# Norm sums at two layer boundaries on TensorE column groups, with the norms as columns

**Profile.** How to read it: one execution, slowest core, us unless ns; L and a number is a source line. 1 busy time by engine, 2 the same in 40 slices (tenths; PEclk the granted TensorE clock), 3 DMA queues, 4 the chain that set the end, 5 groups by cost and what they waited for, 6 DMA issues and landing times.

```text
span 1431.0 us, 20879 instructions
## 1 busy us (share of the span) xinstructions
PE 1374.4 (96%) x8316; PEld 1162.7 (81%) x8316; DVE 936.4 (65%) x1688; ACT 686.8 (48%) x1190; POOL 41.6 (3%) x50
## 2 busy tenths in 40 slices
PE   6999999999999999989999999988999999999998
PEld 3676677778888887669789899987889989888878
DVE  6564664876333434398876787657877777888556
ACT  5434554134322232545455454455556746666445
POOL 0000000000000000200000000010000002000001
PEclk9999999999999999999999999998999999999999
DMA  9431351254322233513234455544543345555552
GB/s 366 169 103 59 139 197 48 71 176 144 103 90 101 91 106 104 193 59 104 88 119 133 155 174 191 180 163 137 191 133 119 104 149 175 192 191 192 198 170 74
DMA packets 57937, 202.21 MB, mean 141 GB/s; under 512 B 6288, under 2 KB 9680, under 8 KB 57840
## 3 DMA queue, kind: packets, MB, share of 16 engines
q1 hardware_dynamic: 55712, 194.27, 40.1%
q0 software_dynamic: 1760, 6.12, 1.3%
q10 hardware_dynamic: 368, 0.48, 0.1%
HBM read 199.80 MB, written 1.05 MB: 140 GB/s over the span
## 4 chain that ended last, share of the span: by engine, by line
PE 83%; DVE 10%; ACT 3%; DMA 2%; issue 1%; SPq 0%; DVEq 0%; ACTq 0%
PE gemm_bank L417 16%; PE gemm_bank L418 15%; PE gemm_bank L419 15%; PE misc_bank L417 4%; PE misc_bank L418 4%; PE misc_bank L419 4%; PE misc_bank L428 3%; PE gemm_bank L428 3%; DVE wlo L1711 2%; PE gemm_bank L573 1%; PE misc_bank L429 1%; PE gemm_bank L429 1%; PE misc_bank L573 1%; PE misc_bank L857 1%; PE gemm_bank L506 1%; PE misc_bank L816 1%
## 5 line engine op out<-in xcount | busy, mean ns | idle before, releaser
L1711 DVE TENSOR_TENSOR wlo<-raw,whi 128x1024 fp32r<-128x1024 f32 x316 | 383.1, 1223 | 74.6 <-ACT whi L1194 71.2
L1194 ACT ACTIVATE whi<-raw 128x1024 fp32r<-128x1024 f32 x316 | 332.6, 1055 | 163.3 <-PE gemm_bank L419 95.9
L417 PE MATMUL gemm_bank<-halves,wlo 128*128 128x256 f32 (+1 forms) x1152 | 376.4, 327 | 16.9 <-DVE halves L2244 4.2
L418 PE MATMUL gemm_bank<-halves,whi 128*128 128x256 f32 (+1 forms) x1152 | 361.4, 314 | 0.0
L419 PE MATMUL gemm_bank<-halves,whi 128*128 128x256 f32 (+1 forms) x1152 | 361.1, 313 | 0.0
L417 PEld LDWEIGHTS gemm_bank<-halves,wlo 128*128 128x128 f32 x1152 | 223.5, 194 | 40.6 <-issue 17.3
L419 PEld LDWEIGHTS gemm_bank<-halves,whi 128*128 128x128 f32 x1152 | 223.9, 194 | 12.0
L418 PEld LDWEIGHTS gemm_bank<-halves,whi 128*128 128x128 f32 x1152 | 224.2, 195 | 11.1 <-issue 0.7
L417 PE MATMUL gemm_bank<-arena_r,wlo 128*128 128x512 f32 (+1 forms) x320 | 108.4, 339 | 0.9 <-DVE wlo L1711 0.9
L419 PE MATMUL gemm_bank<-arena_r,whi 128*128 128x512 f32 (+1 forms) x320 | 107.8, 337 | 0.0
L418 PE MATMUL gemm_bank<-arena_r,whi 128*128 128x512 f32 (+1 forms) x320 | 107.8, 337 | 0.0
(11 more groups left out here) (417 smaller groups left out, 2261.5 us busy)
## 6 DMA issues: line engine op xcount, KB each, us to landing
raw<-in_stream SPq DMA_DIRECT2D x348, 512.0 KB, 3.3
arena<-in_stream SPq DMA_DIRECT2D x16, 512.0 KB, 12.6
x<-in_x SPq DMA_DIRECT2D x1, 1024.0 KB, 6.5
x<-in_ctx SPq DMA_DIRECT2D x1, 1024.0 KB, 9.4
y<-in_hy_decay POOLq DMA_DIRECT2D x2, 512.0 KB, 4.2
arena<-in_gm_ws POOLq DMA_DIRECT2D x2, 512.0 KB, 6.5
const_b<-in_const_b POOLq DMA_DIRECT2D x1, 635.0 KB, 6.3
y<-in_hy_w POOLq DMA_DIRECT2D x2, 256.0 KB, 3.7
```

What stands on the lines that cost most here:

```text
L417: mm(out, w_lo, r_hi, start=first, stop=False)
L418: mm(out, w_hi, r_lo, start=False, stop=False)
L1194: act.activation(self.whi[:, t % SPLIT, :], self.raw_tile(t), ACT.Copy).then_inc(*self.mark("tile_hi", "tile_hi", t))
L1711: dve.tensor_tensor(self.wlo[:, t % SPLIT, :], self.raw_tile(t), self.whi[:, t % SPLIT, :].bitcast(F32), ALU.subtract).then_inc(*self.mark ...
```

**Starting point.**

| | before |
|---|---|
| median of the timed runs | 1434.44 us |
| the profiled execution | 1432.28 us |
| its span, first to last instruction | 1431.0 us |
| granted TensorE clock, mean over the span | 0.987 |
| TensorE matmul busy | 1374.4 us (96%) |
| VectorE busy | 936.4 us (65%) |
| ScalarE busy | 686.8 us (48%) |
| GpSimd busy | 41.6 us (3%) |

**Computes.**

```python
def rms_norm(x, g):
    xf = x.astype(jnp.float32)
    y = xf * lax.rsqrt(jnp.mean(xf * xf, axis=-1, keepdims=True) + EPS)
    return (y * g.astype(jnp.float32)).astype(x.dtype)

def first_block(...):
    for l in range(DEPTH):                       # DEPTH = 2
        h = rms_norm(x, norm_pre[l]) * (1.0 + sc[:, None]) + sh[:, None]
        hc = rms_norm(xc, norm_pre[l]) * (1.0 + scc) + shc
        z = h @ w_in[l]
        zc = hc @ (w_in[l][:, :COL_Q] if last else w_in[l])
        ...
        out = merge_branches(z, (y_a, y_b, y_c), w_branch[l], w_out[l])
        x_new = x + gt[:, None] * rms_norm(out, norm_post[l])
        if not last:
            ...
            xc = xc + gtc * rms_norm(outc, norm_post[l])
        x = x_new

def second_block(x, ...):
        proj = rms_norm_2(x, g_mix[i]) @ w_in[i]
        ...
```

**Modification.** In each output tile ScalarE now writes the branch first and then the square, VectorE multiplies the branch by x and by itself, and TensorE sums the three products over the partitions in three groups of 32 columns of the array, one tile behind (`pe_norm_sum`). After the last tile the three rows are turned into columns, one token on a partition, so that roots and reciprocals work on 2 or 4 columns. The mean square of the new x is put together from the sums and the old x's own mean square (`energy`, for layer 0 from `pe_input_energy` near the start), and each norm is spread back over the partitions by two matmuls. `dve_cross_rows` then goes through the k tiles once a side: branch scaled, new x, h and its low half; behind layer 1 GpSimd adds x. Layer 1 turns its queries (rope 4 to 7) before its keys, the spectrum is made in two halves, the cosines and sines for the second block are made in the later gate tiles, four tiles instead of two go behind the second boundary feature by feature (`pe_last_quad`), and `head_spread`, `ck_w2` and `cv_w2` are loaded in layer 1. `dve_last_sum` and `dve_last_lo` are `dve_cross_sum` and `dve_cross_lo` with the gain `g_mix` and no shift.

```diff
-CROSS_SUMS = (18, 20, 22, 24, 25, 27, 29, 31)
-CROSS_SQ = ((0, 1, 2, 3, 4), (5,), (6, 7), ())
-CROSS_KEYS = ((0, 0), (1, 0), (2, 0), (0, 1), (1, 1), (3, 0), (2, 1), (3, 1))
+CROSS_KEYS = ((0, 0), (1, 0), (2, 0), (3, 0), (0, 1), (1, 1), (2, 1), (3, 1))
...
-POOLED = (("out", 0), ("out", 1), "g_ffn")
+POOLED = ("g_ffn",)
...
+    def both_halves(self, k, part, n):
+        if n == TOK:
+            return self.halves_f[:, k, part * TOK:part * TOK + TOK]
+        return self.halves_f[:, k, :].rearrange("p (s c t) -> p s c t", s=2, c=2)[:, :, part, :]
+    def by_half(self, ap, n):
+        return ap if n == TOK else ap.rearrange("p (s t) -> p s t", s=2)
+    def norm_rows(self, j, n):
+        return self.by_half(self.tmp[:, j % 2, 0:n], n), self.both_halves(4 + j % 2, 1, n), self.both_halves(2 + j % 2, 1, n)
+    def norm_cols(self, q, n):
+        return self.M[0][:, 0:96 * n // P].rearrange("p (i q r) -> p q i r", q=3, r=32)[:, q, :, 0]
+    def spread_bank(self, i):
+        return (self.M[3], self.M[0])[i]
...
+    def pe_norm_sum(self, l, j, n):
+        pe = self.pe
+        for q, src in enumerate(self.norm_rows(j, n)):
+            pe.wait_ge(*self.at(("sq", "xb", "bb")[q], ("out", l), j))
+            m = pe.matmul(self.by_half(self.M[0][32 * q:32 * q + 32, 0:n], n), self.c["mean_all"][:, 0:32], src, start=(j == 0), stop=(j == KT - 1), tile_position=(0, 32 * q))
+        m.then_inc(*self.mark("pe_sum", "summed", ("out", l), j))
+    def pe_norm_turn(self, l, n):
+        self.pe.wait_ge(*self.at("norm_rows", l))
+        for i in range(n // P):
+            m = self.pe.transpose(self.M[0][:, 96 * i:96 * i + 96], self.tmp[0:96, 2, i * P:(i + 1) * P], self.ident[0:96, 0:96])
+        m.then_inc(*self.mark("pe_norm", "norm_cols", l))
+    def pe_norm_spread(self, l, s, i):
+        pe = self.pe
+        pe.wait_ge(*self.at("norm_r", l, i))
+        if s:
+            pe.wait_ge(*self.at("h", l + 1, 0, KT - 1))
+        for e in range(2):
+            r = self.norm_r[:, 4 * i + 2 * s + e:4 * i + 2 * s + e + 1]
+            m = pe.matmul(self.spread_bank(i)[:, e * P:(e + 1) * P], r.broadcast_to([P, P]), self.ident, start=True, stop=True)
+        m.then_inc(*self.mark("pe_norm", "spread_r", l, s, i))
+    def pe_input_energy(self):
+        self.pe.wait_ge(*self.at("tap_add", 0))
+        for i in range(4):
+            self.pe.matmul(self.M[0][:, 8 + i:9 + i], self.tmp[:, 2, i * P:(i + 1) * P], self.c["mean_col"][:, 15:16], start=True, stop=True)
...
+            if step == 2 * KT + 7:
+                for r in range(2):
+                    self.pe_norm_spread(0, 1, r)
...
-        for k in range(KT):
-            self.pe_cross_sum(0, k)
+        self.pe_norm_turn(0, ALL)
+        self.pe_spec(1, 0, 1)
+        for r in range(2):
+            self.pe_norm_spread(0, 0, r)
         self.pe_cross_queries(queries)
         for i, side in CROSS_KEYS:
             self.pe_cross_keys(keys[i], side, (i, side) == (0, 1))
+        self.pe_spec(1, 1, 2)
...
-        pe.wait_ge(*self.at("roped", l, 7))
+        pe.wait_ge(*self.at("roped", l, 3 if l else 7))
...
-                self.pe_sum(("out", l), o - 1, n)
+                self.pe_norm_sum(l, o - 1, n)
             if l == 0 and o in (0, 2):
                 self.pe_hidden(1, o // 2)
             if l == 0 and o == 4:
-                self.pe_taps(1)
-        if l == 0:
-            self.pe.wait_ge(*self.at("taps", 1))
-        self.pe_sum(("out", l), KT - 1, n)
+                self.pe_taps(1, range(3))
+            if l == 0 and o == 5:
+                self.pe_taps(1, range(3, 4))
         if l == 0:
             self.pe_tap_norm(1)
-            self.pe_spec(1)
+        self.pe_norm_sum(l, KT - 1, n)
+        if l == 0:
             self.pe_cross()
             return
-        self.pe.wait_ge(*self.at("rstd", ("out", l)))
-        for k in range(KT):
-            self.pe_sum(("res", l), k, n)
+        self.pe_norm_turn(1, TOK)
+        for r in range(2):
+            self.pe_norm_spread(1, 0, r)
+    def pe_last_quad(self):
+        pe, n = self.pe, 0
+        tiles = self.tiles[self.pe_next:self.pe_next + 4]
+        for i, k in QUAD:
...
+            if k == n:
+                pe.wait_ge(*self.at("hn", "g_mix", k))
+                n += 1
...
-        pe.wait_ge(*self.landed("head_spread"))
-        pe.wait_ge(*self.landed("ck_w2"))
-        pe.wait_ge(*self.landed("cv_w2"))
-        pe.wait_ge(*self.at("rstd", ("res", 1)))
-        self.pe_tiles(2)
-        self.pe_heads(3)
+        self.pe_last_quad()
+        self.pe_tiles(1)
+        for n in range(2):
+            self.pe_head(n)
...
-            self.act_sq(("out", l), j, n, b[:, 0:n]).then_inc(*self.mark("act_sq", "sq", ("out", l), j))
             for s in range(n // TOK):
...
+                act.activation(self.branch_out(j, s), b[:, self.half(s)], ACT.Identity, bias=self.c["zero"], scale=self.mods[l][:, 16 + j, s:s + 1]).then_inc(*self.mark("act_branch", "branch", l, j, s))
+            if j >= 2:
+                act.wait_ge(*self.at("summed", ("out", l), j - 2))
+            act.activation(self.tmp[:, j % 2, 0:n], b[:, 0:n], ACT.Square).then_inc(*self.mark("act_evac", "evac", T.use))
...
+    def act_norm(self, l, n):
+        act = self.act
+        act.wait_ge(*self.at("summed", ("out", l), KT - 1))
+        act.activation(self.tmp[0:96, 2, 0:n], self.M[0][0:96, 0:n], ACT.Copy).then_inc(*self.mark("act_root", "norm_rows", l))
+        act.wait_ge(*self.at("norm_cols", l))
+        act.activation(self.norm_r[:, 0:n // P], self.norm_cols(0, n), ACT.Sqrt, bias=self.c["eps"]).then_inc(*self.mark("act_root", "root_out", l))
+        act.wait_ge(*self.at("energy", l))
+        act.activation(self.norm_r[:, 4:4 + n // P], self.energy[:, 0:n // P], ACT.Sqrt, bias=self.c["zero"]).then_inc(*self.mark("act_root", "root_new", l))
+    def act_cross_h(self, s, a, b):
+        for k in range(a, b):
...
     def act_cross(self):
         act = self.act
-        act.wait_ge(*self.at("summed", ("out", 0), KT - 1))
-        for s in range(2):
-            self.act_cross_root(("out", 0), s)
         self.act_tap_root(1)
         self.act_hi()
-        for k in range(KT):
-            self.act_cross_sq(0, k)
-            if k in (3, 5):
-                self.act_kern(1, (k - 3) // 2)
-        act.wait_ge(*self.at("summed", ("res", 0, 0), KT - 1))
-        self.act_cross_root(("res", 0), 0)
+        self.act_norm(0, ALL)
         act.wait_ge(*self.at("mod", 1))
-        self.act_cross_h(0)
+        self.act_cross_h(0, 0, 1)
+        self.act_kern(1, 0)
+        self.act_cross_h(0, 1, KT)
         for i in range(4):
-            for k in CROSS_SQ[i]:
-                self.act_cross_sq(1, k)
-            self.act_tiles(1)
-        act.wait_ge(*self.at("summed", ("res", 0, 1), KT - 1))
-        self.act_cross_root(("res", 0), 1)
-        self.act_cross_h(1)
+            self.act_hi()
+            self.act_tiles(1, split=False)
+            self.act_cross_h(1, i, i + 1)
+        self.act_cross_h(1, 4, KT)
...
+    def dve_branch(self, l, j, n):
+        v, out = self.dve, self.both_halves(j, 0, n)
+        _, xb, bb = self.norm_rows(j, n)
+        for s in range(n // TOK):
+            v.wait_ge(*self.at("branch", l, j, s))
+        if j >= 2:
+            v.wait_ge(*self.at("summed", ("out", l), j - 2))
+        v.tensor_tensor(xb, out, self.by_half(self.x[:, j, 0:n], n), ALU.mult).then_inc(*self.mark("dve_norm", "xb", ("out", l), j))
+        v.tensor_tensor(bb, out, out, ALU.mult).then_inc(*self.mark("dve_norm", "bb", ("out", l), j))
...
+    def dve_input_energy(self):
+        v, t = self.dve, self.norm_t[:]
+        v.wait_ge(*self.at("tap_root", 0))
+        v.tensor_copy(t, self.M[0][:, 8:12]).then_inc(*self.mark("dve_norm", "input_read"))
+        v.wait_ge(*self.at("input_read"))
+        self.own(v.tensor_tensor(t, t, t, ALU.mult))
+        self.own(v.reciprocal(self.energy[:], t))
+    def dve_norm_factors(self, l, n):
+        v, w = self.dve, n // P
+        t, r, r2, e = self.norm_t[:, 0:w], self.norm_r[:, 0:w], self.norm_r[:, 4:4 + w], self.energy[:, 0:w]
+        v.wait_ge(*self.at("root_out", l))
+        v.reciprocal(r, r).then_inc(*self.mark("dve_norm", "norm_r", l, 0))
+        v.wait_ge(*self.at("norm_r", l, 0))
+        self.own(v.tensor_tensor(t, self.norm_cols(2, n), r, ALU.mult))
+        self.own(v.scalar_tensor_tensor(t, self.norm_cols(1, n), 2.0, t, ALU.mult, ALU.add))
+        self.own(v.tensor_tensor(t, t, r, ALU.mult))
+        for c in range(w):
+            m = v.tensor_scalar(e[:, c:c + 1], t[:, c:c + 1], e[:, c:c + 1], EPS, ALU.add, ALU.max)
+        m.then_inc(*self.mark("dve_norm", "energy", l))
+        v.wait_ge(*self.at("root_new", l))
+        v.reciprocal(r2, r2).then_inc(*self.mark("dve_norm", "norm_r", l, 1))
...
+    def dve_scaled(self, l, s, k):
+        out = self.branch_out(k, s)
```

(173 more changed lines are left out.)

82 lines of the change are left out of this document (29 added, 53 removed).

**Effect.** The kernel needs nearly the same time, 0.22% more.

The change makes the kernel slightly slower: 1437.7 us, median of 14 runs (1435.15 to 1442.82), against 1434.78 us for the kernel before beside it (1432.6 to 1438.17). The ratio is 1.0022, with a 95% interval of 1.0011 to 1.0032, so +2.9 us. The profiled executions, 1436.86 us against 1432.28 us, stand 4.6 us apart; part of that difference is scatter, as will be seen.

What follows compares the result with a forecast made beforehand. TensorE was taken to bound the kernel except in two 16 us gaps behind the last output tiles. Boundary 0 nets nothing, boundary 1 gains about 4 us, up to 0.5 lost near the start: 1430 us, range 1422 to 1438.

Steps and rivals of the forecast that it cites:

- the gain of 4 us behind layer 1: Second boundary, half the columns: first projection at 8.5 us instead of 16, sums cost 3.5 us, net about 4 us gained.
- The price: three sums in column groups, some 0.9 us: Output tiles, on a full TensorE: three norm sums seven more times, some 0.9 us each, 6.3 us in all at boundary 0.
- The strongest rival: Output tiles: the three sums don't overlap, take three times as long, 20 us more, about 1449 us; slower overall had 0.19.
- Boundary 0 nets nothing: Behind layer 0: about 6 us gained in the stage, first query at 11.5 us instead of 16, against 6.3 us of sums.
- VectorE's longer feature step: Behind layer 0: whole feature tiles take 1.85 us instead of about 1.0 a step; queries and second keys starve, about 7 us lost.
- half of 9.8: Stage behind layer 0: half of the 9.8 us of sums of new squares leaves TensorE's queue.
- The 3.4 us that it idles before attention go, as the sines move: Before layer 1's attention: TensorE's 3.4 us of idling go, as queries are turned first and the sines move.
- four joined tiles that end some 7 us earlier: Behind layer 1: with a feature tile every 1.4 us, four tiles joined end some 7 us earlier.
- The input's mean square: Near the kernel's start: making it costs up to 0.5 us.

**Why the prediction was wrong.**

The forecast was 1430 us, 4 us won, all of it behind layer 1. It became 1437.7 us, 2.9 us lost. The step that failed is the gain of 4 us behind layer 1: the traces show half a us to about 1 us there. What turned a draw into a loss is a term that the prediction didn't have: 2.3 us in a stage that the change doesn't touch, from moved addresses.

**The main cause of the measured loss lies outside the work that the change rewrites.** The gate and up tiles of the feed-forward part, which no line of the diff touches, took 126.4 us instead of 124.1: 2.3 us more, in the same 710 matmuls. The cause is where data lie in SBUF. The change allocates three small tensors, 64 bytes on each partition, ahead of older ones, and so moves the gains, positions, the compression's buffers and the constants behind them. With nothing but those three tensors added, unused, the kernel before took 126.4 us in that stage and 1.1 permille (0.2 to 2.0), 1.6 us, more in all. With the three allocated last, the change took 124.1 us there; its time, 1.0015 of before (1.0004 to 1.0026), lies too near the change's 1.0022 to tell the two apart, so that this half rests on the trace. One row of the trace by the instruction's line shows the rate; the numbers behind the colon are the shortest, median and longest duration in ns. Before, after, before with the three tensors, after with them last:

```profile
L428 PE MATMUL misc_bank<-halves,whi x176: 391/395/404, 1203.0 to 1322.8; 128*128 128x512 f32 x176
```

```profile
L444 PE MATMUL misc_bank<-halves,whi x176: 395/398/404, 1205.9 to 1327.9; 128*128 128x512 f32 x176
```

```profile
L431 PE MATMUL misc_bank<-halves,whi x176: 395/398/403, 1203.3 to 1325.3; 128*128 128x512 f32 x176
```

```profile
L444 PE MATMUL misc_bank<-halves,whi x176: 392/395/403, 1209.2 to 1329.0; 128*128 128x512 f32 x176
```

The shift is small, 3 ns of 395 in the median, but the stage has 710 matmuls and TensorE fills 99% of it. The prediction counted no term for it, and no row of before could have given one. Shifting the PSUM banks in the kernel before left the stage at 124.2 us, and so did loading the tables early; shifting the banks back in the change left it at 126.4. The matmuls' own operands (`halves`, `whi`, `wlo`) and the landing buffers lie ahead of the three tensors and didn't move. Which of the moved tensors does it, and how it reaches TensorE, was not tried and stays open.

**"The price: three sums in column groups, some 0.9 us" held nearly.** The strongest rival, groups that don't overlap and 1449 us, didn't come: three groups start together and take 0.99 us for six instructions of 512 columns. Behind layer 0 the output tiles became 6.4 us longer (forecast 6.3), behind layer 1 4.5 us (forecast 3.5), and only six of the seven sums lie between the first and the last branch. The second is larger because a sum in the middle of the weight products costs more than its own columns: with one matmul of 8 columns in its place a tile still took 3.23 us, against 2.88 without and 3.63 with the three sums.

**"Boundary 0 nets nothing" was right in its sum, in part by luck.** Up to the first query the gap shrank from 16.0 to 10.6 us (forecast 11.5). From the last output tile to the attention of layer 1 the change gave back 7.0 us (8.5 us later than before at its start, 1.5 at its end; forecast 6), against the 6.4 us of sums. The terms inside were less good. VectorE's longer feature step was to starve the queries and keys for about 7 us. The waits of TensorE for its rows in the kernel after, 632 to 702 us, are four (total, times, longest):

```profile
PE gemm_bank L433 <- DVE halves L2341: 4.6, 4, 2.8
```

The longest, 2.8 us, is the end of the gap itself (before, that end was one wait of 4.2 us), so that 1.8 us were lost to starving. On the other side, of the sums of new squares 3.5 us left TensorE in this stage, not half of 9.8, and half of the filter's spectrum and the context's norm spreads, 2.6 us, which the forecast didn't count, came in.

**"The 3.4 us that it idles before attention go, as the sines move" left out the price at the other end.** The wait did go. But in the gate tiles VectorE also makes the low halves of the weights, and with the sines' rows between them TensorE waits for it; the kernel came out 2.7 us later between the merged branches and the first output tile of layer 1. Without the sines in those tiles the stretch was 2.9 us shorter, and the whole ran at 1.0011 instead of 1.0022 (the intervals overlap). With the sines back in their old place it ran at 1.0046, and in its trace attention took 5.2 us longer. So moving them was right and was not free.

**"Net about 4 us gained" behind layer 1 is the step that failed.** It was worked out from a first projection 8.5 instead of 16 us behind the last product, four joined tiles that end some 7 us earlier, and 3.5 us of sums. The first two held: the projection came 7.9 us behind the last product, so that the change was 0.4 us later than before there, after 7.9 us at the last branch; and the 96 products of the four tiles ended 23.2 us behind the last product instead of 29.9, 6.7 us earlier. But the path goes on from what waits for two of these tiles, the compression of the keys, and that started only 2.6 us earlier behind the last product (22.0 us instead of 24.6). The windows of the first us behind the gap and of the whole stage up to the sum of the fourth head's squares, before and then after:

```profile
974.49:983.00 8.51, 8.51 (x50) 8.43 (x51) 6.94 (x15) 5.12 (x12) 0.00 (x0) 0.71 0.17 59
974.49:1007.37 32.88, 29.84 (x223) 28.65 (x223) 23.32 (x44) 22.03 (x42) 0.00 (x0) 0.92 0.43 145
```

```profile
974.88:982.00 7.12, 6.63 (x29) 6.34 (x30) 7.12 (x14) 1.67 (x4) 3.61 (x6) 0.50 0.23 74
974.88:1011.53 36.65, 32.46 (x223) 30.20 (x223) 25.18 (x47) 20.80 (x41) 3.89 (x6) 0.86 0.38 123
```

After, TensorE begins its projections at a granted clock of 0.50 (the 1.2 GHz level), behind a gap in which it was busy for 4.1 of 8.0 us, and stays there for 7.1 us, with 29 matmuls; it also waits 0.48 us for the second feature tile. Before, it begins at 0.50 too, and stays there for 5.0 us, with 21 matmuls.

The larger part is the joining. Before, the two `zc` tiles were written at 980.1 and 983.0 us and ScalarE began on the keys at once. In the joined order 24 products of two heads stand ahead of the last one of the `zc` tiles, and ScalarE makes the rounded half of a weight tile (1.06 us, first row below) before it copies both out at 988.1 us. The compression starts 5.6 us later:

```profile
987.09 1.06 ACT whi L1263
988.15 0.54 ACT arena L1295 x2
...
990.31 1.25 DVE y L2463 x4
...
999.93 3.74 DMA raw<-in_stream
...
1011.53 0.70 PE misc_bank L1046 x2
```

against, in the chain of waits before,

```profile
982.99 0.39 ACT arena L1226
...
984.74 1.27 DVE y L2323 x4
...
995.14 4.41 DMA raw<-in_stream
...
1007.37 1.22 PE misc_bank L978 x2
```

That the clock is the smaller part is seen in the other profiles: in the five with two `zc` tiles first, the compression starts 8.8 to 8.9 us behind the first projection; in the six with four tiles joined, 12.7 to 14.1 us. The 12.7 is the change with its banks shifted back, where the clock was at 0.50 for only 4.1 us behind the first projection, less than before. So at most 1.4 of the 5.2 us between 8.9 and 14.1 are the clock's.

Of the 7.5 us won in the gap 3.8 went back by the fourth head's squares, and 1.2 came again behind it. Against sums of 4.5 us this leaves about half a us: 5.0 us arrived instead of 7, and the sums cost 1.0 us more than forecast. With the second boundary alone put back to the old order, the trace took the same 374.3 us from layer 1's first scores to the last norm spread, and the time was 1.4 permille longer, with overlapping intervals.

**The sum.** From layer 0's first scores to the last norm spread the terms are: sums −10.9, first gap and stage to attention +7.0, attention and merging +0.7, sines −2.7, second gap +7.5, given back −3.8, regained +1.2. That is −0.9 us (each term is rounded): 956.4 us became 957.3. It is not clear of scatter: with the banks shifted back, and with the three tensors allocated last, the change took 956.1 and 958.2 us there. The input's mean square costs 0.9 us at the start (forecast at most 0.5), and the addresses 2.3 us. The three together, 4.1 us, are most of the 4.6 us between the two profiles. That difference also holds 1.2 us from a stretch ahead of any change, which lies between 57.8 and 59.2 us in all profiles, and 0.6 us the other way behind the gate and up tiles; both are scatter. The timed difference is 2.9 us.

**What to carry to other kernels.**

A gap on the critical path that closes by 8 us is worth 8 us only if the consumer behind it also starts earlier: follow the chain to the next operation that several results have to meet at, and look at what joining tiles does to the first result that another engine waits for. Count work added to a stream that TensorE already fills by what a tile's cadence becomes, and not by its own columns. When a stage that the diff doesn't touch changes its rate with the same instructions, compare the addresses: adding the new tensors, unused, to the old kernel, and allocating them last in the new one, shows it in the traces of two runs.

**What the runs showed of the hardware.**

That 64 bytes per partition change the rate of matmuls whose own operands stay where they are was not expected. In all seven profiles with the addresses moved the gate and up tiles took 126.44 us, on three chips, and in all four without (before, the same with its banks shifted or its tables early, and the change with its tensors last) 124.17 us; over 352 pairs of matmuls, that is 6.5 ns a pair. The Trainium skill, page "SBUF — State Buffer", section "SBUF: two separate sides", says that engines and DMA can't contend with each other for the memory, and places contention in the port that GpSimd and VectorE share and in the DMA's own ports. The shared port doesn't explain it: GpSimd is 0.00 busy in the stage in both kernels, and VectorE works 104.1 us in it with either placing (104.09 before, 104.13 with the three tensors).

Column groups of 32 do run side by side, as the Trainium skill, page "TensorE: Matmul & The Clock Gate", section "Why this matters for your kernels", says of small outputs at distinct groups; the trace agrees, since three started at 945.15 us and six instructions of 256 columns took 0.56 us. What they cost in the middle of other work is another number: 0.75 us a tile, of which 0.35 us is there already with a single matmul of 8 columns.
